# One layer of a hybrid diffusion backbone on eight cores: loads in one queue, weights stored as images, padded queries

### Which function is being tuned?

```python
def _layer(x, cond, attend, ...):
    sa, ca, ga, sf, cf, gf = _modulation(cond, w_mod, b_mod)       # silu(cond) @ w_mod
    h = _modulated_norm(x, norm_mix_g, sa, ca)                      # rms(x)*g*(1+ca)+sa
    p, q, k, v, gp, gn = _mixer_inputs(h, w_in, q_norm_g, k_norm_g)
    na = attend(q, k, v)
    pool = _pool_mixer(p, pool_w, pool_scale)
    x = x + ga * _merge(pool, na, gp, gn, w_pool_proj, w_na_proj, w_o)
    h = _modulated_norm(x, norm_ffn_g, sf, cf)
    x = x + gf * _conv_ffn(h, w_up, ffn_conv_w, ffn_conv_b, w_down)
    return x, k, v

# prompt: dense attention inside each of 32 requests of 256 tokens
# sample: 2 x 2048 latent tokens on a grid 64 wide, window 8 x 16 with a bias per head,
#         in one softmax with 512 cached keys
s_loc = einsum("bhrnqd,bhrnkd->bhrnqk", qb, kb) * scale + bias
s_ctx = einsum("bhrnqd,bhkd->bhrnqk", qb, k_ctx) * scale
prob = softmax(concatenate([s_loc, s_ctx], -1))
```

### What does the change do?

- **First loads.** POOL issues the token chunks too, in one queue: x0, mod 0, x1, mod 1, x2, mod 2, x3, mod 3, the two halves of the key unit, the value unit, x4 to x16, then the query and pool units. Every chunk has a place of its own (`xin`, and the places of `hT_s`, `KT_s` and ring slot 3 while those are unused), but 11 to 14, which take the slots of 0 to 3 again. SP issues only stores.
- **Order of keys.** N no longer has the Ln and Exp: NR does them for two to four chunks together (0 to 3, 4 to 5, 6 to 7, 8 to 10, 11 to 13, 14 to 16), and X is VectorE's multiplication, placed by itself. Sections mod 6 and after wait for `norm_x(16)`.
- **Images.** The host stores each weight unit as [128, 4096] with 16 KB in a row per partition; a unit is one transfer with one row per partition, the gate, up, and pool/na-projection units too (two transfers before).
- **Bias.** `EB` has one row per partition and tile; the first table waits for S(2, 3), behind mod 9 alone; the second gate unit now stands behind the first gate row unit (`row_unit(0, 0)`), which waits for the cached keys' transposes.
- **Queries.** `Q_s` holds the even heads with zeros in partitions 64 to 127, `Q1_s` (in the unused columns of `hT_s`) the odd heads with zeros in 0 to 63. The two matmuls of an AS step have 128 rows each. VectorE writes the zeros once and evicts each of the 8 sample query tiles in two halves.
- **Last group.** The last four output tiles are done one after the other over all 22 chunks of the contraction; VectorE, not POOL, adds their residual.

```diff
 def _kv_plan():
-    out = [("N", c) for c in range(4)] + [("T", (0, i)) for i in range(4)] + [("MOD", 3)]
...
+    out = N(0, 1, 2, 3) + R(0, 3) + X(0, 1, 2, 3) + T(0, 0, 1, 2, 3) + [("MOD", 3)]
+    out += K(0) + K(1) + KR(0) + K(2) + KR(1) + N(4) + K(3) + KR(2) + N(5) + V(0) + KR(3) + R(4, 5) + N(6) + X(4, 5) + V(1) + N(7) + V(2) + K3(0) + R(6, 7)
+    out += X(6, 7) + V(3) + K3(1) + T(1, 0, 1) + K3(2) + T(1, 2, 3)
+    out += K(4) + K(5) + K3(3) + KR(4) + K(6) + KR(5) + N(8) + K(7) + KR(6) + N(9) + V(4) + KR(7) + N(10) + R(8, 10) + X(8, 9, 10) + V(5) + K3(4) + N(11) + V(6) + K3(5)
+    out += T(2, 0, 1) + N(12) + V(7) + K3(6) + T(2, 2) + N(13) + K3(7) + T(2, 3) + R(11, 13) + X(11, 12, 13)
...
+        more = [N(14), N(15), N(16), R(14, 16) + X(14, 15, 16)] if g == 2 else [[]] * 4
...
+        flat = lambda r: r.rearrange("p k c -> p (k c)")
+        image = lambda key, place, src, freed_by, n=8: unit(key, place, [(lambda r: flat(r[:, 0:n, :]), src[:, 0:512 * n])], freed_by)
...
+        def x_load(c):
+            if 11 <= c < 15:
+                e.wait_ge(*at("n.xh", c - 11))
+            src = xp[c * 128:(c + 1) * 128, :] if c < 8 else xs[(c - 8) * 128:(c - 7) * 128, :]
+            e.dma_start(out=xat(c), in_=src).then_inc(*dma(xsem(c), c))
         for u in (0, 1, 2, 3):
+            x_load(u)
             mod_unit(u, u)
...
+        in_unit("v", 0, 3, ("V.mm", 16))
+        for c in range(4, 15):
+            x_load(c)
+        for f in ring.take("ring3", ("x",), (("n.xh", 16),))[1]:
+            e.wait_ge(*at(*f))
+        x_load(15)
+        x_load(16)
+        in_unit("q", 1, 1, ("Q.mm", (3, 3)))
+        in_unit("p", 2, 0, ("PS.mm", 3))
...
-                e.wait_ge(*(at("S.mm", (3, 3)) if t == 0 else at("PV.mm", (3, 3))))
+                e.wait_ge(*(at("S.mm", (2, 3)) if t == 0 else at("PV.mm", (3, 3))))
...
         mod_unit(9, 3)
+        eb_load(0, 0)
         g_unit("p", 0, 0, 1)
+        row_unit(0, 0, 4)
         g_unit("p", 0, 1, 3)
-        eb_load(0, 0)
-        row_unit(0, 0, 4)
+        eb_load(0, 1)
         row_unit(0, 1, 2)
-        eb_load(0, 1)
...
-                        i = e.matmul(ps[:, b + o, p0:p0 + n], lhsT=KT_s[64 * o:64 * o + 64, j, kc0:kc0 + 128],
-                                     rhs=Q_s[64 * o:64 * o + 64, j, t * 257 + q0:t * 257 + q0 + n], start=ctx, stop=True, skip_group_check=True)
+                        i = e.matmul(ps[:, b + o, p0:p0 + n], lhsT=KT_s[:, j, kc0:kc0 + 128],
+                                     rhs=qs(o, j)[:, t * 257 + q0:t * 257 + q0 + n], start=ctx, stop=True, skip_group_check=True)
...
+                if k == (0, 2):
+                    for o in range(2):
+                        e.memset((Q_s, Q1_s)[o][64 - 64 * o:128 - 64 * o, :, 0:514], 0.0)
...
+                    for o in range(2):
+                        h = slice(64 * o, 64 * o + 64)
+                        i = stt(qs(o, j)[h, (t - 2) * 257:(t - 1) * 257], ps[h, bank[("Q",) + k], 0:n], gq[h, :], rstd[h, s, 0:n], ALU.mult, ALU.mult)
...
-                for u in range(3):
-                    r = ready(("dn", j, u))
-                    for oi in range(4):
+                last = (j, gr) == (1, 2)
+                for a in range(4 if last else 3):
+                    for c in range(3 if last else 4):
+                        u, oi = (c, a) if last else (a, c)
+                        r = ready(("dn", j, u))
...
+                    if (j, gr) == (1, 2):
+                        e.wait_ge(*at("dn.gf", k))
+                        tt(yb, yb, xres_s[:, oi, 512:1024], ALU.add).then_inc(*inc("dn.yv", k))
```

More of the change, by code:

```diff
@@ L355, in pool_engine @@
-        o_unit = lambda uu, place: unit(("o", uu), place, [(whole, wo[:, :, uu * 512:(uu + 1) * 512])], ("O1.mm", (11, uu)))
+        flat = lambda r: r.rearrange("p k c -> p (k c)")
+        image = lambda key, place, src, freed_by, n=8: unit(key, place, [(lambda r: flat(r[:, 0:n, :]), src[:, 0:512 * n])], freed_by)
+        mod_unit = lambda u, place: image(("mod", u), place, w_mod[u], ("mod.mm", u))
+        in_unit = lambda k, place, n, freed_by: image((k,), place, w_in[n], freed_by)
+        row_unit = lambda which, uu, place: image(("row", which, uu), place, w_mod[6 * which + 4 + uu], ("row.mm", (which, uu)))
@@ L500, in pool_engine @@
                     dn_unit(1, 2)
-                for oi in range(4):
+                for oi in range(0 if (j, gr) == (1, 2) else 4):
                     k = (j, gr, oi)
@@ L690, in pe_engine @@
                 if not ctx:
-                    e0 = sum(_step_width(t, q) for q in range(4, s))
+                    e0, wt = sum(_step_width(t, q) for q in range(4, s)), sum(_step_width(t, q) for q in range(4, 9))
                     for o in range(2):
-                        e.matmul(ps[:, b + o, 0:w], lhsT=identB[:, :], rhs=EB[:, t, o, e0:e0 + w], start=True, stop=False, skip_group_check=True)
+                        e.matmul(ps[:, b + o, 0:w], lhsT=identB[:, :], rhs=EB[:, t, o * wt + e0:o * wt + e0 + w], start=True, stop=False, skip_group_check=True)
                 for cc, p0, q0, n in segs:
@@ L1430, in _bias_tables @@
     R0 = 8 * j
-    eb = np.full((4, 2, 128, 2, EBW), NEG, np.float32)
+    eb = np.full((4, 2, 128, 2 * EBW), NEG, np.float32)
     p = np.arange(128)
     for t in range(2):
-        off = 0
+        off, wt = 0, sum(_step_width(t, k) for k in range(4, 9))
+        tab = eb[:, t, :, 0:2 * wt].reshape(4, 128, 2, wt).copy()
         for k in range(4, 9):
@@ L1445, in _bias_tables, with _images @@
                 vals = rpb[:, dr, dc].reshape(4, 2, 128, n).transpose(0, 2, 1, 3)
-                eb[:, t, :, :, off + p0:off + p0 + n] = np.where(ok[None, :, None, :], vals, NEG)
+                tab[:, :, :, off + p0:off + p0 + n] = np.where(ok[None, :, None, :], vals, NEG)
             off += _step_width(t, k)
+        eb[:, t, :, 0:2 * wt] = tab.reshape(4, 128, 2 * wt)
     return eb
+def _images(w, columns):
+    kc = w.shape[0] // 128
+    w3 = w.reshape(kc, 128, w.shape[1]).transpose(1, 0, 2)
+    out = np.zeros((len(columns), 128, 8, 512), np.float32)
+    for n, parts in enumerate(columns):
+        at = 0
+        for c0, width in parts:
+            out[n, :, 0:kc, at:at + width] = w3[:, :, c0:c0 + width]
+            at += width
+    return out.reshape(len(columns), 128, 4096)
 _NC_CACHE = {}
```

141 lines of the change are left out of this document (51 added, 90 removed).

### Where does the old version spend its time?

The page is one execution under the profiler, slowest core; times in us unless marked ns, Lnnn a source line. Parts: engine busy times, 40 slices in busy tenths (PEclk is TensorE's granted clock), DMA queues, the critical chain, the costliest instruction groups (busy, mean ns, idle before and its releaser), DMA issues.

```text
span 848.9 us, 14318 instructions; the slowest of 8 cores (832.7 to 848.9 us)
## 1 busy us (share of the span) xinstructions
PE 747.3 (88%) x4740; PEld 410.3 (48%) x4740; DVE 466.2 (55%) x700; ACT 366.5 (43%) x636; POOL 254.0 (30%) x256
## 2 busy tenths in 40 slices
PE   0368659998778999998798999999999999999997
PEld 0224325454424444445466546666555555544443
DVE  3044635338744566455344578988888888411111
ACT  4044534687446444441433365655566655300000
POOL 2032500061100211103543542744444444323332
PEclk9998789999879999999999999999999999999999
DMA  9987690397795888507974980964434342413111
GB/s 188 156 151 215 155 202 17 51 101 99 100 160 102 121 126 133 83 1 128 221 100 68 206 114 12 119 83 54 53 51 57 53 63 33 73 51 88 63 75 62
DMA packets 92954, 84.66 MB, mean 100 GB/s; under 512 B 7378, under 2 KB 84050, under 8 KB 92884
## 3 DMA queue, kind: packets, MB, share of 16 engines
q0 software_dynamic: 77792, 61.94, 50.4%
q1 hardware_dynamic: 15092, 21.81, 9.0%
HBM read 128.89 MB, written 10.49 MB: 164 GB/s over the span
## 4 chain that ended last, share of the span: by engine, by line
PE 69%; DMA 17%; issue 4%; ACT 4%; DVE 4%; POOL 2%; POOLq 0%; DVEq 0%; ACTq 0%; SPq 0%
PE ps L822 17%; PE ps L839 13%; PE ps L826 9%; PE ps L733 7%; DMA sb_ring<-w_in 4%; PE ps L746 3%; DMA sb_xres_p<-xp 3%; DMA sb_xin<-xs 3%; DMA sb_EB<-eb 2%; DMA sb_ring<-w_mod 2%; PE ps L712 2%; PE ps L697 2%; PE ps L759 2%; DMA sb_ring<-w_np 2%; PE ps L622 2%
## 5 line engine op out<-in xcount | busy, mean ns | idle before, releaser
L1031 DVE SCALAR_TENSOR_TENSOR sb_tab<-ps,sb_cvec,sb_tab 128x510 f32<-128x510 f32 (+1 forms) x264 | 196.4, 749 | 30.7 <-ACT sb_tab L1015 11.1
L822 PE MATMUL ps<-sb_hT_p,sb_ring 128*128 128x512 bf16 x704 | 155.9, 379 | 0.8 <-DVE sb_tab L1031 0.8
L1015 ACT ACTIVATE sb_tab<-ps,sb_cvec 128x512 f32<-128x512 f32 x132 | 102.3, 778 | 94.6 <-PE ps L822 61.6
L487 POOL TENSOR_TENSOR sb_actT<-sb_tab 128x512 bf16<-128x512 f32 x66 | 84.0, 1273 | 135.8 <-ACT sb_tab L996 135.8
L839 PE MATMUL ps<-sb_ring,sb_actT 128*128 128x512 bf16 x528 | 114.1, 379 | 0.0
L822 PEld LDWEIGHTS ps<-sb_hT_p,sb_ring 128*128 128x128 bf16 x704 | 68.6, 98 | 79.4 <-issue 1.3
L826 PE MATMUL ps<-sb_hT_s,sb_ring 128*128 128x258 bf16 x704 | 81.0, 273 | 1.0 <-DVE sb_tab L1031 1.0
L839 PEld LDWEIGHTS ps<-sb_ring,sb_actT 128*128 128x128 bf16 x528 | 51.7, 98 | 62.1
L826 PEld LDWEIGHTS ps<-sb_hT_s,sb_ring 128*128 128x128 bf16 x704 | 68.3, 97 | 14.7 <-issue 1.3
L939 ACT ACTIVATE sb_PT<-ps 128x514 bf16<-128x514 f32 (+1 forms) x72 | 44.3, 616 | 63.0 <-PE ps L697 62.2
L1023 DVE TENSOR_TENSOR sb_ybuf<-ps,sb_GF 128x512 f32<-128x512 f32 x24 | 16.6, 692 | 95.6 <-PE ps L839 95.6
(11 more groups left out here) (173 smaller groups left out, 1070.4 us busy)
## 6 DMA issues: line engine op xcount, KB each, us to landing
sb_ring<-w_mod POOLq DMA_DIRECT2D x12, 1024.0 KB, 20.5
sb_ring<-w_up POOLq DMA_DIRECT2D x22, 512.0 KB, 9.1
sb_ring<-w_in POOLq DMA_DIRECT2D x18, 512.0 KB, 12.7
sb_xin<-xs SPq DMA_DIRECT2D x9, 512.0 KB, 8.9
sb_xin<-xp SPq DMA_DIRECT2D x8, 512.0 KB, 7.7
sb_xres_p<-xp POOLq DMA_DIRECT2D x8, 512.0 KB, 14.7
sb_ring<-w_down POOLq DMA_DIRECT2D x4, 1024.0 KB, 9.5
yp<-sb_ybuf SPq DMA_DIRECT2D x16, 256.0 KB, 2.0
```

The costliest lines, as they stand in the source:

```text
L487: e.tensor_tensor(out=dst, in0=tab[:, s, 0, :], in1=tab[:, s, 1, :], op=ALU.mult).then_inc(*inc("act.T", k))
L822: i = e.matmul(ps[:, b, :], lhsT=r[:, kc, o0:o0 + 128], rhs=hT_p[:, kc, t * 512:(t + 1) * 512], start=kc == 0, stop=kc == 7)
L1015: e.activation(out=dst, in_=src, func=AF.Identity, scale=cvc[:, ch, 1:2], bias=cvc[:, ch, 3:4]).then_inc(*inc("cv.%s0" % nm, k))
L1031: return e.scalar_tensor_tensor(out=out, in0=a, scalar=s, in1=b, op0=op0, op1=op1)
```

### How fast was the old version?

| | us |
|---|---|
| median of 3 runs | 849.35 |
| lowest, highest | 848.52, 852.5 |
| span of the profiled execution, slowest core (7) | 848.9 |
| spans of the eight cores | 832.7 to 848.9 |
| busy: PE, PEld, DVE, ACT, POOL | 747.3, 410.3, 466.2, 366.5, 254.0 |

### What did the forecast say?

PE work bounds up-projection and sample attention; full DMA engines bound the start, and PE stops for late loads and norms elsewhere. Terms sum to -29.2 from 848.9, giving 819.7, plus 0.45 for the median: 820 us, range 802 to 838.

### Did it help?

The edit saved 2.5% of the run time.

The changed kernel takes **828.0 us** (median of 4 runs, 827.69 to 828.6) where the kernel before takes 850.12 (848.52 to 852.5): ratio 0.975, 95% interval 0.9724 to 0.9776. Its profiled execution has a span of 827.0 us on the slowest core (6), 21.9 less than before. The forecast was 820 with a range of 802 to 838. In some executions the cores of one die show a lower granted clock and take longer; the times and ratios here are those of the other executions.

What follows compares the result with a forecast made beforehand.

Steps and rivals of the forecast that it cites:

- First loads, +2.0: Start to first keys: chunk 3 now lands last, its norm chain follows, so first keys come 2.0 us later.
- Keys, -18.4: Keys and values up to the first query: waits for value unit, chunk 6 and last chunk leave; 18.4 us sooner.
- rival of faster long rows: Weight loads: 16 KB rows read at a higher rate, keys and merge reach their bounds; 811 us, chance 0.15.
- ScalarE's pairs, -1.5: Keys: six of nine Ln and Exp pairs leave ScalarE, most beside PE; 1.5 us of 4.2 taken.
- Queries, +3.3: Query stage: zero fills ahead of the first `Q_s` cost 1.8 us and doubled evictions 1.5.
- First bias table, -5.5: Start of attention: table issued some 20 us sooner, so its 4.71 us wait and half clock leave; 5.5 us faster.
- Padded queries, -5.0: Sample's attention: full-row score matmuls save 0.07 us in each of 72 steps, 5.0 us.
- rival of a doubled stream: Sample's attention: full rows only add the second head's columns, 8.3 us dearer instead of -5.0; 833 us, chance 0.08.
- Merge, -3.0: Sample's merge: the 4.08 us wait ends a chain from late residual chunks 2 and 3; 3.0 us faster.
- What is late next: Asked at first loads (chunk 3's chain, 2.0 us later) and first bias table (VectorE's pooling chain, 0.5 us).
- End, -0.6: Kernel's end: VectorE's 0.69 us replaces POOL's 1.29 for the last tile's addition; 0.6 us faster.
- norm-bound rival: Keys: bound by their norms on ScalarE, VectorE and POOL, so only the long stop leaves, -8.5; 830 us, chance 0.18.

Runs made afterwards that it cites:

- run 9: Changed kernel with Ln and Exp done for each chunk right behind its square, as before: ratio 0.9765, 828.38 us.
- run 6: Changed kernel with all weights read in the reference's 2 KB rows, gate and up units in two transfers with 1 KB rows: ratio 0.9837, 834.8 us.
- run 11: Changed kernel with chunks 4 to 16 in four slots issued by SP, and query unit, pool unit and mod 6 issued as before: ratio 1.0011, 848.5 us.
- run 10: Changed kernel with chunks 4 to 16 in four slots issued by SP, query and pool units still issued ahead, mod 6 behind the last norm: 836.52 us.
- run 8: Changed kernel with the sample's chunks 8 to 16 issued by SP again between the stores, keeping the new places: ratio 0.9766, 828.9 us.
- Run 2: Changed kernel with the two zero fills ahead of the first query norm's wait on VectorE: ratio 0.9708, 823.15 us.
- run 1: Changed kernel with the sample's queries unpadded: one tile, no zero fills, one eviction, score matmuls of 64 rows: ratio 0.9748, 829.0 us.
- run 7: Changed kernel with weights in the reference's rows and the first bias table at its old place: ratio 0.9896, 840.6 us.
- run 5: Changed kernel with the first bias table issued at its old place, behind both gate units and the prompt's last score block: ratio 0.978, 828.54 us.
- Run 3: Changed kernel with the merge's projections of blocks 2 and 6 emitted ahead of the prompt chunks' norm multiplications: ratio 0.9645, 819.25 us.
- run 12: Changed kernel with early fills, new merge order, single norms for chunks 0 to 3 and the prompt's pooling copies on ScalarE: ratio 0.9604, 813.1 us.

### Why was the prediction right and where it was not?

- **First loads, +2.0.** Measured +1.4 (first keys 46.76 for 45.32; medians +0.8). Right, with the chain as written: run 9 takes the wait for chunk 3's group out and the keys come 2.1 us sooner.
- **Keys, -18.4.** Measured -18.7 from core to core, -15.7 in the medians, as the slowest core of before had a longer long stop than others (10.45 against 6.8 to 9.6). The sum held, and that it was met so closely is partly luck: two of its causes did not hold. The value unit's 3.96 was put down to order and its landing to a rate that images do not change ("I take nothing"); by run 6 it is the images, and order alone leaves that wait. The rival of faster long rows was right about the place behind mod 3 and wrong about the sections ahead of it. The 10.45 was taken as a load's wait that placed chunks end. What ends it is that the query unit, the pool unit and mod 6 no longer go just ahead of chunk 16 (run 11 against run 10, and run 8), and this step did not name them; which of the three counts most no run shows. The places matter because they let the chunks go ahead of these units: with four slots, the units stood ahead of chunk 16 (run 11) or ahead of chunks 4 to 7 (run 10). Four slots with the units behind chunk 16 were not run.
- **ScalarE's pairs, -1.5** inside that sum. Run 9 gives them back: the first query comes 1.7 later (133.7 for 132.0), which fits, but the time does not change by more than its interval, so this size is not shown in the time.
- **Queries, +3.3.** Measured +9.2 (medians +7.6): the step that failed most. It laid the fills into VectorE's idle 1.74 us ahead of the first sample query. That idle time is the wait for the query's norm, and the diff has the fills behind that wait. The matmuls that need the bank ran 17.2 us after the first query (151.98 against 134.81) where they ran 12.9 after it before (166.34 against 153.48), and the stop was 4.26 for 1.8, with the lower clock behind it. Run 2 shows this half; the doubled evictions were sized at 1.5, and 3.8 is left to them by the difference of runs 2 and 1.
- **First bias table, -5.5.** The size is right: 5.7 by run 7 against run 6. The cause was only half seen: the place of the issue is one way, the single transfer per gate unit another, and either is enough (runs 5, 6).
- **Padded queries, -5.0.** Measured -5.4 (run 1). The rival of a doubled stream is out: that run would have been 8.3 shorter in the attention. With the query stage counted, padding as written is worth nothing (0.9748 without it); with the fills moved (run 2 against run 1) it gains 1.6 by these two stages and 3.4 by the ratios, whose intervals overlap.
- **Merge, -3.0.** Measured +0.3 in the medians, +1.0 on the slowest cores. The step that failed in its mechanism: the wait was put down to the residual's loads because POOL waited for one. The loads came, and the norm's chain behind them, in an order written by hand, held the same bank for 3.81. "What is late next" was not asked here. Run 3 settles it.
- **End, -0.6.** Measured -0.7 (118.4 for 119.1), and 0.5 more in the up-projection, where 0 was put.

Sum on the slowest cores: queries 5.9 dearer, merge 4.0 dearer, attention 1.8 better (12.3 for 10.5), keys 0.3 and the rest 0.6 better: 7.2 of the 7.3 between 29.2 and 21.9. The result lies at the price of the norm-bound rival (830), but not by its mechanism: it had the first query 10 us later.

Half settled is what holds the sample's keys near 94 us when the first keys come sooner (runs 9, 12). The step for the keys let the stores pass, as nobody on PE waits for them. In the changed kernel the stores of the first keys and values land 26 to 28 us after their issue at worst, POOL waits 4.55 us for one and VectorE 2.62 for another, and on core 6 the chain of waits leads through one for 26.08 us. VectorE's wait for it is at most 2.6 us on any core there and 2.6 to 5.9 in run 9: by the traces, the 2 us that run 9 gains at the first keys go into this wait. But the stores are not the only bound. On cores 1, 3 and 4 of the changed kernel the chain leads through none, and the sample's keys come at 94.2 to 95.6; in run 8 no engine waits for a store, and they come at 95.3. No run takes the stores' wait away with all else equal.

### What carries over to other kernels?

A load is late by what was issued just ahead of it, in any queue: move the big transfers that nobody needs yet behind all loads that are needed sooner (moved only ahead of it, they delayed the chunks before it, run 10), and see that no slot keeps those loads from going first. When a wait is removed, read the whole chain behind it on every in-order engine that it passes: a bank held by the norm's multiplications looked like a late load until the load came. An instruction put ahead of an eviction is free only if it also stands ahead of that eviction's wait.

### What was not expected of the hardware?

- With the DMA engines full (1.03 and 1.11), units read as one row of 16 KB per partition came 12% faster than in rows of 2 KB (183 against 164 GB/s from 30 to 45 us), but not faster with chunks among the units from 12 to 30 us (198 against 195). The value unit landed 34.7 us after its issue against 41.4.
- Two waits of TensorE of 3.81 and 2.72 us were worth 9.9 us: the granted clock was 0.86 from 385 to 410 us with the first of them and 1.00 without.
- Three transfers of 2.1 MB in one queue kept a transfer of 0.52 MB in another for 23 us.
